# Hybrid decoder layer on eight cores: the causal mask of the attention scores moved from TensorE to GpSimd

## The edit

A second tile, `cb_own`, holds a copy of the part of the gate sums (512 keys) that piece 4 reads; SP loads it behind `cb`. POOL adds `beyond` to the first 128 columns of `cb` and of `cb_own`, and DVE waits for these adds (before piece 0 and before piece 4) where it waited for the load. Piece 4 reads `cb_own`; piece 2, which needs the same part without the triangle, still reads `cb`. TensorE's 128-column product goes, and with it the copy `beyond_r`, which DVE made at the start. `later` moves into the first pass's own tiles, which makes room.

```diff
+OWN_PART = ROWS[BOTH][1]
...
-        self.beyond, self.beyond_r = sb("beyond", [P, P]), sb("beyond_r", [P, P], F32R)
+        self.beyond = sb("beyond", [P, P])
...
-        for dst, src in ((c.ident_r, c.ident), (c.later_r, c.later), (c.beyond_r, c.beyond)):
+        for dst, src in ((c.ident_r, c.ident), (c.later_r, later)):
             nc.vector.tensor_copy(dst[:], src[:]).then_inc(c.dve_made, 1)
...
+    cb_own = sb("cb_own", [P, 1, BANK])
     cb = sb("cb", [P, 1, S])
...
+        def load_own_sums(h):
+
+            if h >= 1:
+                sp.wait_ge(scored, PIECES * h)
+            sp.dma_start(cb_own[:], cum_in[h:h + 1, cols(OWN_PART)].partition_broadcast(P)).then_inc(own_loaded, 16)
...
         head_keys.load(sp, 0, slice(S - 2 * P, S))
+        load_own_sums(0)
         load_values(0)
...
                 load_sums(h + 1)
+                load_own_sums(h + 1)
                 if h % 2 == 1:
                     load_values((h + 1) // 2)
...
+        def mask_sums(h):
+
+            for loaded, block in ((cb_loaded, cb[:, 0, 0:P]), (own_loaded, cb_own[:, 0, 0:P])):
+                pool.wait_ge(loaded, 16 * (h + 1))
+                nc.gpsimd.tensor_tensor(block, block, c.beyond[:], ALU.add).then_inc(sums_masked, 1)
...
         for s in range(EARLIER):
             if s % 2 == 0:
+                mask_sums(s // 2)
                 cut_values(s // 2)
             decayed_key(s - 1)
             low_logs(s)
+        mask_sums(FH - 1)
         decayed_key(EARLIER - 1)
         cut_values(FH - 1)
...
                 if r == 0:
-                    dve.wait_ge(cb_loaded, 16 * (h + 1))
+                    dve.wait_ge(sums_masked, OWN * h + 1)
                     dve.wait_ge(t_ready, PIECES * h)
                     dve.wait_ge(p_ready, 2 * h)
+                if r == BOTH:
+                    dve.wait_ge(sums_masked, OWN * (h + 1))
...
-                nc.vector.tensor_tensor_reduce(out=probabilities(qt, at, end), in0=ring("score", h, r)[:], in1=cb[:, 0, at:end],
+                nc.vector.tensor_tensor_reduce(out=probabilities(qt, at, end), in0=ring("score", h, r)[:],
+                                               in1=cb_own[:, 0] if r == BOTH else cb[:, 0, at:end],
...
                 nc.tensor.matmul(bank[:], q[:, 0, mine], kst[:, at:end], start=True, stop=False)
-                if r % PARTS == 0:
-                    nc.tensor.matmul(bank[:, 0:P], c.ident_r[:], c.beyond_r[:], start=False, stop=False)
                 nc.tensor.matmul(bank[:], q[:, 1, mine], kst[:, at:end], start=False, stop=True).then_inc(s_ready, 1)
```

More of the change, by code:

```diff
@@ L164, in __init__ @@
         self.ident, self.ident_r = sb("ident", [P, P]), sb("ident_r", [P, P], F32R)
-        self.later, self.later_r = sb("later", [P, P]), sb("later_r", [P, P], F32R)
+        self.later_r = sb("later_r", [P, P], F32R)
         self.ones = sb("ones", [P, P])
         self.carry_r = sb("carry_r", [P, P], F32R)
-        self.beyond, self.beyond_r = sb("beyond", [P, P]), sb("beyond_r", [P, P], F32R)
+        self.beyond = sb("beyond", [P, P])
         self.neg_half = sb("neg_half", [P, FH])
@@ L620, in first_pass @@
     v_stage, cb_t = sb("v_stage", [P, 2, BANK]), sb("cb_t", [P, P])
-    sig = sb("sig", [P, OWN, BANK])
+    sig, later = sb("sig", [P, OWN, BANK]), sb("later", [P, P])
     work, normed, turned, qss, qrs = (arena.late("p_" + n, shape, dt) for n, shape, dt in (
@@ L718, in constants @@
             nc.gpsimd.memset(c.ident[:], 0.0).then_inc(made, 1)
-            nc.gpsimd.memset(c.later[:], 1.0).then_inc(made, 1)
+            nc.gpsimd.memset(later[:], 1.0).then_inc(made, 1)
             nc.gpsimd.memset(c.beyond[:], 0.0).then_inc(made, 1)
@@ L729, in constants @@
                                     pattern=[[-1, P]], channel_multiplier=1).then_inc(made, 1)
-            nc.gpsimd.affine_select(out=c.later[:], in_=c.later[:], compare_op=ALU.is_gt, fill=0.0, base=0,
+            nc.gpsimd.affine_select(out=later[:], in_=later[:], compare_op=ALU.is_gt, fill=0.0, base=0,
                                     pattern=[[-1, P]], channel_multiplier=1).then_inc(made, 1)
@@ L839, in _ @@
             sigmoid(HF0, n, within.f_tok[:, n], c.acc_free, n)
-        act.wait_ge(c.dve_made, 9)
+        act.wait_ge(c.dve_made, 8)
         nc.scalar.copy(ff_hi_at, c.ff).then_inc(ff_hi, 1)
@@ L994, in _ @@
         dve.wait_ge(c.pool_made, 13)
-        for dst, src in ((c.ident_r, c.ident), (c.later_r, c.later), (c.beyond_r, c.beyond)):
+        for dst, src in ((c.ident_r, c.ident), (c.later_r, later)):
             nc.vector.tensor_copy(dst[:], src[:]).then_inc(c.dve_made, 1)
-        nc.vector.tensor_copy(c.carry_r[:], c.later[:]).then_inc(c.dve_made, 1)
-        dve.wait_ge(c.dve_made, 4)
+        nc.vector.tensor_copy(c.carry_r[:], later[:]).then_inc(c.dve_made, 1)
+        dve.wait_ge(c.dve_made, 3)
         nc.vector.tensor_copy(c.carry_r[0:1, :], c.ones[0:1, :]).then_inc(c.dve_made, 1)
@@ L1006, in _ @@
         nc.vector.tensor_tensor(c.ff, c.ff, c.w1[:].unsqueeze(2).broadcast_to([P, DT, FH]), ALU.mult).then_inc(c.dve_made, 1)
-        dve.wait_ge(c.dve_made, 9)
+        dve.wait_ge(c.dve_made, 8)
         recurrence_query(0)
@@ L1111, in gate_products @@
             pe.wait_ge(gl_dve, 5)
-            nc.tensor.matmul(misc[:, 0:P], c.later[:], gate[:].rearrange("p h n -> p (h n)"), start=True, stop=False)
+            nc.tensor.matmul(misc[:, 0:P], later[:], gate[:].rearrange("p h n -> p (h n)"), start=True, stop=False)
             nc.tensor.matmul(misc[:, 0:P], c.ones[:], sums_ex[:].rearrange("p h n -> p (h n)"), start=False, stop=True).then_inc(gl_pe, 1)
@@ L1236, in second_pass @@
                          "e_done", "kd_done", "state_done", "v_done"))
-    (cb_loaded, v_loaded, v_hi, v_cut, s_ready, scored, p_ready, t_ready, t_hi, t_lo, pv_done, o_copied,
+    (cb_loaded, own_loaded, sums_masked, v_loaded, v_hi, v_cut, s_ready, scored, p_ready, t_ready, t_hi, t_lo, pv_done, o_copied,
      fold_ready, folded, recip_done, fin) = (sem(n) for n in (
-         "cb_loaded", "v_loaded", "v_hi", "v_cut", "s_ready", "scored", "p_ready", "t_ready",
+         "cb_loaded", "own_loaded", "sums_masked", "v_loaded", "v_hi", "v_cut", "s_ready", "scored", "p_ready", "t_ready",
          "t_hi", "t_lo", "pv_done", "o_copied", "fold_ready", "folded", "recip_done", "fin"))
@@ L1958, in down @@
                 m.then_inc(c.down_ready, 1)
-        pe.wait_ge(c.dve_made, 8)
+        pe.wait_ge(c.dve_made, 7)
         for s in range(EARLIER):
```

## What the kernel has to compute

```python
c = cumsum(log_sigmoid(f_logit + f_bias))          # by head, over the tokens
s = einsum('bhqd,bhkd->bhqk', q, k) + (c[..., :, None] - c[..., None, :])
p = softmax(where(kpos <= qpos, s, -inf))          # causal
o = einsum('bhqk,bhkd->bhqd', p, v)
```

## The kernel as it stood

| | |
|---|---|
| runs | 744.93, 745.22, 745.54 us |
| the profiled execution's own time | 745.57 us |
| its span on the slowest core (core 6) | 743.9 us |
| spans of the other cores | 739.8 to 742.3 us |
| PE, PEld, DVE, ACT, POOL busy | 99%, 87%, 60%, 53%, 22% |
| granted TensorE clock over the span | 0.998 to 1.000 of 2.4 GHz |

### One profiled run, no edit

How to read it: one execution, slowest core, us unless ns; L and a number is a source line. 1 busy time by engine, 2 the same in 40 slices (tenths; PEclk the granted TensorE clock), 3 DMA queues, 4 the chain that set the end, 5 groups by cost and what they waited for, 6 DMA issues and landing times.

```text
span 743.9 us, 11493 instructions; the slowest of 8 cores (739.8 to 743.9 us)
## 1 busy us (share of the span) xinstructions
PE 736.4 (99%) x4445; PEld 646.6 (87%) x4445; DVE 449.4 (60%) x721; ACT 397.1 (53%) x589; POOL 162.2 (22%) x200
## 2 busy tenths in 40 slices
PE   9998999999999999999999999999999999999998
PEld 8887999999999888888888888888889899988996
DVE  4688656766675584564654545466876676564531
ACT  4685534444432365765757575667645665354330
POOL 1022547535252302223131323131400000000000
PEclk9999999999999999999999999999999999999999
DMA  8986665353444397465607052624246666654511
GB/s 238 277 242 175 155 229 186 119 189 103 145 154 136 109 300 205 132 185 170 183 30 212 29 156 53 161 60 163 104 143 199 225 227 226 226 170 170 185 42 56
DMA packets 57973, 120.32 MB, mean 162 GB/s; under 512 B 4032, under 2 KB 32960, under 8 KB 56000
## 3 DMA queue, kind: packets, MB, share of 16 engines
q1 hardware_dynamic: 57920, 119.59, 52.4%
HBM read 104.83 MB, written 14.75 MB: 161 GB/s over the span
## 4 chain that ended last, share of the span: by engine, by line
PE 89%; DMA 4%; DVE 4%; SPq 1%; issue 1%; ACT 1%; POOL 0%; DVEq 0%
PE banks L117 20%; PE banks L119 19%; PE banks L118 19%; PE banks L1936 4%; PE banks L1935 4%; PE banks L1933 4%; PE banks L1834 3%; DMA raw<-in_weights 3%; PE banks L1848 2%; DVE w_lo L282 2%; PE banks L556 2%; PE banks L1822 2%; PE banks L1825 2%; PE banks L1855 2%; PE banks L1801 2%; DMA r_spare<-in_weights 2%
## 5 line engine op out<-in xcount | busy, mean ns | idle before, releaser
L117 PE MATMUL banks<-w_hi,x_hi 128*128 128x512 f32 (+1 forms) x632 | 226.0, 358 | 2.1 <-DVE w_lo L282 2.1
L119 PE MATMUL banks<-w_hi,x_lo 128*128 128x512 f32 (+1 forms) x632 | 222.1, 351 | 0.0
L118 PE MATMUL banks<-w_lo,x_hi 128*128 128x512 f32 (+1 forms) x632 | 221.9, 351 | 0.0
L117 PEld LDWEIGHTS banks<-w_hi,x_hi 128*128 128x128 f32 x632 | 119.9, 190 | 17.7 <-issue 2.3
L119 PEld LDWEIGHTS banks<-w_hi,x_lo 128*128 128x128 f32 x632 | 119.8, 190 | 17.0
L118 PEld LDWEIGHTS banks<-w_lo,x_hi 128*128 128x128 f32 x632 | 120.0, 190 | 15.3
L277 DVE TENSOR_TENSOR w_lo<-raw,w_hi 128x1024 fp32r<-128x1024 f32 x48 | 56.6, 1221 | 20.2 <-ACT w_hi L262 19.9
L262 ACT CAST w_hi<-raw 128x1024 fp32r<-128x1024 f32 x48 | 47.8, 1047 | 21.2 <-PE banks L119 11.0
L328 ACT CAST x_hi<-x_raw 128x1024 fp32r<-128x1024 f32 x30 | 31.4, 1047 | 37.2 <-PE banks L119 36.5
L332 DVE TENSOR_TENSOR x_lo<-x_raw,x_hi 128x1024 fp32r<-128x1024 f32 x30 | 43.8, 1461 | 4.7 <-ACT x_hi L328 4.7
L282 DVE SCALAR_TENSOR_TENSOR w_lo<-raw,w,w_hi 128x512 fp32r<-128x512 f32 x56 | 38.9, 747 | 12.4 <-ACT w_hi L267 8.6
(11 more groups left out here) (254 smaller groups left out, 1635.3 us busy)
## 6 DMA issues: line engine op xcount, KB each, us to landing
raw<-in_weights SPq DMA_DIRECT2D x99, 512.0 KB, 5.5
x_raw<-in_x_t SPq DMA_DIRECT2D x30, 512.0 KB, 4.8
p_x_tok<-in_x_tok SPq DMA_DIRECT2D x16, 512.0 KB, 5.4
keys<-p_turned SPq DMA_DIRECT2D x16, 512.0 KB, 3.7
a_cb<-gate_sums SPq DMA_DIRECT2D x8, 1024.0 KB, 6.3
kst<-keys SPq DMA_DIRECT2D x14, 512.0 KB, 6.2
values<-p_v_stage SPq DMA_DIRECT2D x16, 256.0 KB, 3.0
a_v_raw<-values SPq DMA_DIRECT2D x4, 1024.0 KB, 10.2
```

The costliest lines, as they stand in the source:

```text
L117: nc.tensor.matmul(out, l_hi, r_hi, start=first, stop=False)
L118: nc.tensor.matmul(out, l_hi, r_lo, start=False, stop=False)
L119: return nc.tensor.matmul(out, l_lo, r_hi, start=False, stop=last)
```

## A guess before measuring

PE, busy 99% of the span, was taken as the bound. Thirteen masks at 0.11 save 1.43 us, with adds, queues and lock at 0: from the median 745.22 to 743.8, range 743.0 to 745.4.

## Timing with the edit

The edit hardly moved the run time (-0.19%).

The changed kernel takes **743.79 us** (median of 19 runs) against 745.22 for the kernel before in 19 runs beside it, a ratio of 0.9981 with a 95% interval of 0.9974 to 0.9988: 1.4 us less. The forecast was 743.8. Both medians are over all runs; the ratio leaves out the two runs before and the three after in which cores of one die were granted a lower clock (781 to 836 us).

What follows compares the result with a forecast made beforehand.

Steps and rivals of the forecast that it cites:

- 0.11 for each mask: PE's score stream, pieces 0 and 4: each mask product costs 0.11 us, bounds 0.06 to 0.17.
- third rival: PE: each mask costs 0.17 and its weights' loads fall away too, giving 743.0 us; chance 0.10.
- Three masks that don't count: Head 4 piece 4 and head 7 pieces 0 and 4: waits hide the masks, leaving thirteen of sixteen.
- The lock between POOL and DVE in head 7: POOL's adds beside DVE's weight cut on the shared port: taken as 0, with 1.0 us as the other end.
- first rival: Head 7: a POOL add holds up DVE's weight cuts, costing 0.5 to 1.0 us, giving 744.3 to 744.8; chance 0.22.
- POOL's adds free in the other heads: Two adds per head, 0.5 us each, fit POOL's 1.79 us idle before the value split: cost 0.
- the step on the queues: SP's extra load per head: cost 0, at most a few tenths that DVE's idle time absorbs; head 0 tightest.
- The slower rival: Heads 1 to 6: POOL's pair outlasts its 1.8 us idle, 4.3 us lost, giving 748.1; chance 0.06.
- slack of 1.05: Between DVE's third score ending and PE's sixth starting: 1.05 us of delay absorbed before PE stalls.
- the second rival: Attention path: shorter PE stream only meets more waits on ACT or DVE, time about 745.2 us; chance 0.12.

Runs made afterwards that it cites:

- e9_after: The changed kernel timed again, unaltered, against the kernel before: 744.29 us, ratio 0.9983; attention stage 234.00 to 234.02 us.
- e6_piece4_on_pe: Changed kernel with a 128-column product put back on TensorE in piece 4 alone: attention stage 234.75 to 234.79 us, faster execution 746.22.
- e1_no_mask: Kernel before with its mask products removed and nothing in their place: attention stage 233.77 to 233.79 us on most cores; 763.18 us on a lower-clocked chip.
- e2_both: Changed kernel with 128-column products put back on TensorE beside POOL's adds: attention stage 235.55 to 235.59 us on most cores; 763.83 us on a lower-clocked chip.
- e10_early: Changed kernel with head 7's adds moved ahead of the last but one decayed key: 743.68 us, ratio 0.9975 to the kernel before.
- e8_pool_6_more: Changed kernel with six more 128-column POOL adds behind the pair in heads 1 to 6: attention stage 237.98 to 238.07 us, one execution 749.64.

## Looking back

### Why the prediction was right, point by point

- **The time** (743.8 forecast, 743.79 measured) and the place, PE's stream in the attention, were right. That the two agree to 0.01 is luck: the runs of each kernel scatter by more, and from the first score to the last instruction the change is worth 1.24 (the median core of before, 454.83, against that of e9_after, 453.59), not 1.43. The error is one term, the lock below.
- **0.11 for each mask** was right for both pieces: by the spacing of starts, by the head-by-head table, and by putting back one mask at a time. The 0.12 was measured for piece 0. The late first product stayed late, so the third rival's 0.17 falls. The Trainium skill (TensorE: Matmul & The Clock Gate, section Back-to-back issue gap), which gives 56 ns for an isolated matmul of 128 columns, would have made it half the gain; the runs show both halves, the slot and the slower successor.
- **Three masks that don't count** was right, but one of the three reasons was wrong. Behind head 4 the low product now starts at 423.33 and the next matmul at 423.85 (core 2): a gap of 0.52 where the earlier trace rows had 0.40, the mask's 0.11 added to a wait. In head 7, piece 0's 0.11 is lost at the third score. For piece 4 of head 7 the step that failed is "there too the bank, not the mask, sets the start": from fifth to sixth score it was 0.57 (523.86 to 524.43 in the trace of before) and is 521.06 - 520.60 = 0.46, so the sixth score does come 0.11 earlier. I took the end of DVE's fourth score at 524.34 for the release because it stood just ahead. The ring of three goes through the mix turns of the output projection too, and by the code the sixth score takes the bank of the *third*, which in the trace of before was read by 522.46 + 0.75 = 523.21. After the change it starts at 521.06, before DVE's fourth is over (520.34 + 0.74 = 521.08). Yet this mask doesn't count, by a wait that the prediction did not see: 0.09 of its 0.11 is lost 3 us later, where the recurrence waits for ACT's copy, as e6_piece4_on_pe shows by putting this mask back at no cost behind that wait. That ACT's copy is what holds PE there is read from the rows and the code; no run moved it. So thirteen masks count to the end: 13 x 0.11 = 1.43; e1_no_mask, which has no adds, gives 1.57 - 0.09 = 1.48.
- **The lock between POOL and DVE in head 7**, taken as 0 with 1.0 as the other end, was 0.22. The first add did behave as the row at 217.58 said; the second, which started 0.12 ahead of the cut, held the cut up for 0.22. So 1.48 - 0.22 = 1.26 is left of the 1.43 forecast. The first rival had the mechanism and a price of 0.5 to 1.0, over twice too much: when the cut starts, at most 516.10 + 0.46 - 516.22 = 0.34 of the add is left. The experiments e2_both and e10_early show this 0.22 by itself, added and taken away.
- **POOL's adds free in the other heads** was right, with 0.47 for the 0.5 estimated. Head 0, called the tightest, did come late: DVE's fifth score there waits 0.58 for POOL's second add, which waits for the load. Timeline of POOL and DVE, head 0, core 2 of the changed kernel:

```profile
291.42 0.47 POOL L1343 TENSOR_TENSOR a_cb_own<-a_cb_own,beyond 128x128 f32<-128x128 f32 x1 [4.30 <-DMA a_cb_own<-gate_sums]
291.92 0.69 DVE L1583 CUSTOM_DVE_ANT_0 a_p<-banks,a_cb_own 128x512 f32<-128x512 f32 x1 [0.58 <-POOL a_cb_own L1343]
```

  PE didn't feel it, as the step on the queues said ("at most a few tenths that DVE's idle time absorbs"): core 2 stands 0.12 behind core 0, where DVE doesn't wait, from its second score on, which is before this wait, and still 0.12 at the start of head 1.
- **The slower rival** did not happen, because the pair takes 0.9 and not 3.6; but e8_pool_6_more shows its mechanism: a late split makes DVE's third score late, and PE's sixth once its slack is gone. Its price was near, 4.3 for 3.57 us of adds, which is what eight take there (377.14 to 380.71), against 4.06 measured, in part by luck as said above. Its slack of 1.05 was that of the kernel before; the changed kernel has 0.82.
- **No effect** (the second rival) is excluded by the attention stage of all cores.

### What to carry to other kernels

What a small matmul costs in a stream is the change in distance between its neighbours' starts (0.11 us here), neither its duration (0.22) nor its own slot (0.06); and it counts only where no wait comes behind it, in the same stage or the next, so name the very buffer or copy that each later matmul waits for before counting it or striking it off. Work moved to an engine with room costs nothing as long as it fits in that engine's idle time at that place and stays off the tiles' port while the critical engine needs it: look in the list for a wait on something slow, such as ACT's decayed key here, and put it there. To see a gain of 0.2% in a kernel whose slowest core changes from run to run, measure the stage between two named instructions on every core.

### What the runs showed of the hardware

- GpSimd's add that waits for DVE is not let in between two DVE operations that follow each other: at 514.03 it sat through a weight cut and a_lnf_lo, 2.11 us for 0.46 of work, and went when DVE read a bank. The Trainium skill (SBUF — State Buffer, section Who interferes with whom) says that the port is an exclusive lock and that issue order decides who blocks; the second add (516.10 ahead of 516.22) and e8_pool_6_more agree, for the subtract shown from 381.82 ends 3.26 later, 2.26 behind the end of x_lo, and a_f ends 0.56 behind the subtract. For the first add the rule says only that DVE went first, by 0.01; that it kept the port for a second instruction is what these runs add.
- A start that the profile shows for POOL is therefore not the start of its work. A duration above the usual one says how long it waited.
- The stretch up to the first score, in which weights are loaded, ends between 284.6 and 289.0 on the sixteen cores of the two profiles, three times the whole gain apart. With a late load such as core 2's above, it decides which core is the slowest.
